# A joined RWKV stage without GpSimd; gate tiles moved out of attention, modulation units into the recurrence

### What is the reference?

```python
z = h @ w_in[i]
z_a, z_b, z_c = split_cols(z, (RWKV_IN_WIDTH, DSA_IN_WIDTH, DIL_IN_WIDTH))
y_a = rwkv7_branch(z_a, tshift_mu[i], rwkv_w0[i], rwkv_w_up[i], ...)   # token shift, decay, recurrence, gate
y_b = dsa_branch(z_b, cos, sin, icos, isin)
y_c = dilated_branch(z_c, cos, sin)
x = x + jnp.concatenate([y_a, y_b, y_c], axis=-1) @ w_out[i]
...
# dilated_branch: three groups joined by a softmax over their lse
alpha = jax.nn.softmax(jnp.stack(lses, axis=2), axis=2)
o = (o * alpha[..., None].astype(o.dtype)).reshape(B, S, DIL_WIDTH)
return o * jax.nn.silu(g)
...
# second block
mod = jax.nn.silu(c) @ w_ada[l] + b_ada[l]
```

### Which lines change?

- The gate's three RWKV tiles (9 to 11) are no longer made during attention. They are made in the joined stage, in one bank with two weight slots, evicted by ScalarE; their token shift is one ScalarE activation and one VectorE operation for each tile, also there. Tile 12 stays in attention.
- The joined stage's three GpSimd multiplications of 128x1536 go to VectorE.
- The twelve modulation units move from the joined stage to the recurrence, with two slots of 1 MB instead of three, their weights in `h`. The side products of the recurrence now stand at two places of a chunk, the units at the third.
- The output projection's ring in the joined stage has two slots instead of three.

```diff
-ADA_ROUNDS, ADA_STRIPS, ADA_SLOTS = 3, 4, 3
+ADA_ROUNDS, ADA_STRIPS, ADA_SLOTS = 3, 4, 2
...
-        side = SideProjection(nc, M, [mixed(j) for j in range(early, N_R)], KT, h, ring, 4, (6, 7))
+        rest = [*range(early, R_G), R_WA]
+        side = SideProjection(nc, M, [mixed(j) for j in rest], KT, h, ring, 4, (6, 7))
...
         @block.sync
         def _(sp):
-            ada.load(sp)
+            gates.load(sp)
             side.load(sp)
...
                 nc.tensor.matmul(ps[:, 3 + i % 4, :], up[w, j * P:(j + 1) * P], z[w, R_WA, :], start=True,
                                  stop=True).then_inc(s["raised"], 1)
+            gates.multiply(pe, KT)
             for g in range(3):
                 for j in range(2):
                     pe.wait_ge(s["diag_ready"], 2 * g + j + 1)
...
-            ada.multiply(pe, ADA_K)
+            gates.multiply(pe, 2 * KT)
             pe.wait_ge(s["inv_norm"], 1)
...
-            ada.multiply(pe, ADA_ROUNDS * ADA_K)
-            pe.wait_ge(s["ada_taken"], ADA_ROUNDS)
+            gates.multiply(pe, gates.products)
             pe.wait_ge(s["combined"], 3)
+            pe.wait_ge(s["gate_raw"], RP)
             side.multiply(pe, side.products // 2)
...
+            act.wait_ge(s["stay_ready"], 1)
+            gates.take(act, 1)
...
+            gates.take(act, 2)
...
+            gates.take(act, 3)
+            for j in range(RP):
+                act.wait_ge(s["gate_raw"], j + 1)
+                nc.scalar.activation(z[:, R_G + j, :], raw[:, R_G + j, 1:S + 1], ACT.Identity,
+                                     scale=stay[:, j:j + 1]).then_inc(s["gate_kept"], 1)
...
-        @block.gpsimd
-        def _(pool):
-            pool.wait_ge(s["scale_ready"], RP)
-            nc.gpsimd.tensor_tensor(k, k, bt[:, :, :], ALU.mult).then_inc(s["k_ready"], 1)
-            pool.wait_ge(s["kk_ready"], RP)
-            pool.wait_ge(s["k_ready"], 1)
-            nc.gpsimd.tensor_tensor(bt[:, :, :], at[:, :, :], rate[:, :, :], ALU.mult).then_inc(s["rated"], 1)
-            pool.wait_ge(s["exps"], 2)
-            pool.wait_ge(s["rated"], 1)
-            nc.gpsimd.tensor_tensor(bt[:, :, :], bt[:, :, :], grow[:, :, :], ALU.mult).then_inc(s["grown"], 1)
-            pool.wait_ge(s["grown"], 1)
...
+            dve.wait_ge(s["scale_ready"], RP)
+            own.mark(V.tensor_tensor(k, k, bt[:, :, :], ALU.mult))
             dve.wait_ge(s["first_ready"], 1)
...
-            ada.take(dve, 0)
...
-            ada.take(dve, 1)
...
-            ada.take(dve, 2)
-            dve.wait_ge(s["k_ready"], 1)
...
+            dve.wait_ge(s["kk_ready"], RP)
+            own.mark(V.tensor_tensor(bt[:, :, :], at[:, :, :], rate[:, :, :], ALU.mult))
...
+            own.mark(V.tensor_tensor(bt[:, :, :], bt[:, :, :], grow[:, :, :], ALU.mult))
+            for j in range(RP):
+                dve.wait_ge(s["gate_kept"], j + 1)
+                own.mark(V.scalar_tensor_tensor(out=z[:, R_G + j, :], in0=raw[:, R_G + j, 0:S],
+                                                scalar=M.cols("mu")[:, R_G + j:R_G + j + 1], in1=z[:, R_G + j, :],
+                                                op0=ALU.mult, op1=ALU.add))
...
                 def _(sp):
-                    side.load(sp)
+                    side.load(sp, 0, 3)
+                    ada.load(sp, 0, units // 2)
+                    side.load(sp, 3)
+                    ada.load(sp, units // 2, units)
...
-                        side.multiply(pe, side.products * (3 * c + 1) // (3 * NCH))
+                        side.multiply(pe, side.products * (2 * c + 1) // (2 * NCH))
                         pe.wait_ge(s["x_ready"], c + 1)
...
-                        side.multiply(pe, side.products * (3 * c + 2) // (3 * NCH))
+                        ada.multiply(pe, units * c // (NCH - 1))
                         pe.wait_ge(s["sa_ready"], c + 1)
```

More of the change, by code:

```diff
@@ L362, in attach, with load @@
         self.s = s
-    def load(self, sp):
-        for i in range(ADA_ROUNDS * ADA_K):
+    def load(self, sp, first, last):
+        for i in range(first, last):
             if i >= ADA_SLOTS:
@@ L400, in attach, with load @@
         self.s = s
-    def load(self, sp):
-        for j, (weights, _) in enumerate(self.tiles):
+    def load(self, sp, first=0, last=None):
+        for j in range(first, len(self.tiles) if last is None else last):
             if j >= self.slots:
                 sp.wait_ge(self.s["side_done"], j - self.slots + 1)
-            sp.dma_start(self.ring[:, j % self.slots], weights).then_inc(self.s["side_landed"][j % self.slots], 16)
+            sp.dma_start(self.ring[:, j % self.slots], self.tiles[j][0]).then_inc(self.s["side_landed"][j % self.slots], 16)
     def multiply(self, pe, upto):
@@ L783, in shift @@
             pool.wait_ge(s["beside"], 3 * late)
-        steps = [(j, i) for j in range(late, N_R) for i in range(2)]
+        steps = [(rest.index(R_WA), i) for i in range(2)]
         def shift_late(dve, s, taken, most):
             for _ in range(most):
-                if not steps or steps[0][0] >= early + taken:
+                if not steps or steps[0][0] >= taken:
                     return
-                j, i = steps.pop(0)
+                n, i = steps.pop(0)
                 if i == 0:
-                    dve.wait_ge(s["side_taken"], j - early + 1)
-                    ins = nc.vector.tensor_tensor(mixed_z[:, j, :], raw[:, j, 0:S], raw[:, j, 1:S + 1], ALU.subtract)
-                else:
-                    dve.wait_ge(s["between"], 2 * (j - late) + 1)
-                    ins = nc.vector.scalar_tensor_tensor(out=mixed_z[:, j, :], in0=mixed_z[:, j, :], scalar=M.cols("mu")[:, j:j + 1],
-                                                         in1=raw[:, j, 1:S + 1], op0=ALU.mult, op1=ALU.add)
+                    dve.wait_ge(s["side_taken"], n + 1)
+                    ins = nc.vector.tensor_tensor(mixed_z[:, R_WA, :], raw[:, R_WA, 0:S], raw[:, R_WA, 1:S + 1], ALU.subtract)
+                else:
+                    dve.wait_ge(s["between"], 1)
+                    ins = nc.vector.scalar_tensor_tensor(out=mixed_z[:, R_WA, :], in0=mixed_z[:, R_WA, :],
+                                                         scalar=M.cols("mu")[:, R_WA:R_WA + 1], in1=raw[:, R_WA, 1:S + 1],
+                                                         op0=ALU.mult, op1=ALU.add)
                 ins.then_inc(s["between"], 1)
@@ L905, in _, with combine_and_prepare @@
                     dve.sem_inc(s["t_ready"], 1)
-def combine_and_prepare(nc, M, dg, od, maxima, sums, y, room, z, at, bt, kt_, bonus, end_decay, up, ada, side, sbt, col):
+def combine_and_prepare(nc, M, dg, od, maxima, sums, y, room, z, at, bt, kt_, bonus, end_decay, up, gates, side, raw, sbt, col):
     ps = M.ps
     r, k, v = z[:, R_R:R_R + 3, :], z[:, R_K:R_K + 3, :], z[:, R_V:R_V + 3, :]
-    keep, lse = sbt("keep", [P, RP]), sbt("lse", [P, 24])
+    keep, lse, stay = sbt("keep", [P, RP]), sbt("lse", [P, 24]), sbt("stay", [P, RP])
     logw, cum, rate, tmp, grow = (sbt(x, [P, RP, S]) for x in ("logw", "cum", "rate", "tmp", "grow"))
@@ L921, in combine_and_prepare @@
                tanh_done=0, raised=0, sig_done=0, kk_made=0, squares=0, normed=0, root=0, inv_norm=0, kk_spread=0,
-               kk_ready=0, log_ready=0, exps=0, scale_ready=0, k_ready=0, rated=0, grown=0, rk_ready=0, rk_summed=0, dve=0,
-               **SideModulation.SEMAPHORES, **SideProjection.SEMAPHORES) as (block, s):
-        ada.attach(s)
+               kk_ready=0, log_ready=0, exps=0, scale_ready=0, rk_ready=0, rk_summed=0, stay_ready=0, gate_raw=0, gate_kept=0,
+               gate_landed=2, gate_done=0, dve=0, **SideProjection.SEMAPHORES) as (block, s):
+        gates.attach(dict(side_landed=s["gate_landed"], side_done=s["gate_done"], side_taken=s["gate_raw"]))
         side.attach(s)
@@ L1007, in _ @@
             own.mark(V.tensor_scalar(keep[:, :], M.cols("k_a"), -1.0, 1.0, ALU.mult, ALU.add))
+            V.tensor_scalar(stay[:, :], M.cols("mu")[:, R_G:R_G + RP], -1.0, 1.0, ALU.mult, ALU.add).then_inc(s["stay_ready"], 1)
             for j in range(RP):
@@ L1060, in _ @@
             own.mark(V.tensor_copy(end_decay[:, :, :], tmp[:, :, CH - 1:S:CH]))
-            dve.wait_ge(s["rated"], 1)
-            own.mark(V.scalar_tensor_tensor(out=at[:, :, :], in0=at[:, :, :], scalar=-1.0, in1=logw[:, :, :],
+            own.step(V.scalar_tensor_tensor(out=at[:, :, :], in0=at[:, :, :], scalar=-1.0, in1=logw[:, :, :],
                                             op0=ALU.mult, op1=ALU.mult))
+            own.mark(V.tensor_tensor(bt[:, :, :], bt[:, :, :], grow[:, :, :], ALU.mult))
[4 more added lines that the diff above has]
+                                                op0=ALU.mult, op1=ALU.add))
             dve.wait_ge(s["rk_summed"], 3)
@@ L1070, with rwkv_branch @@
 EARLY_OUT = 4
-def rwkv_branch(nc, M, x, h, y, raw, z, dg, maxima, sums, up, w_out, w_ada, ada_rows, col):
```

(30 more changed lines are left out.)

### What did one profiled run look like?

One profiled execution on the slowest core, in us unless ns is written; L12 is line 12 of the kernel. 1 busy time (PEld: TensorE's weight loads), 2 busy tenths in 40 slices (PEclk: granted clock), 3 DMA queues, 4 the chain that ended last, 5 costly groups with the idle time before them and its releaser, 6 DMA issues. The chain is left out here.

```text
span 2783.5 us, 44983 instructions
## 1 busy us (share of the span) xinstructions
PE 2380.3 (86%) x19022; PEld 1294.0 (46%) x19022; DVE 1009.4 (36%) x1798; ACT 461.7 (17%) x844; POOL 248.6 (9%) x180
## 2 busy tenths in 40 slices
PE   7979969868989886969778965899699859999998
PEld 3634428633454333844333443796344454444443
DVE  1076675231037666432223543743210141211112
ACT  1011422011002240101212322221100110001000
POOL 0022210000020401000014513000000000000000
PEclk9999979989999997989898975999899959999999
DMA  4112050021202122002101000001122048999996
GB/s 145 50 61 68 9 200 3 21 83 62 98 0 87 49 93 108 18 21 92 38 23 68 23 3 0 3 4 33 49 88 76 30 182 350 422 422 422 422 422 283
DMA packets 55187, 322.49 MB, mean 116 GB/s; under 512 B 6368, under 2 KB 9056, under 8 KB 25184
## 3 DMA queue, kind: packets, MB, share of 16 engines
q1 hardware_dynamic: 55008, 319.92, 29.5%
HBM read 317.80 MB, written 2.10 MB: 115 GB/s over the span
## 5 line engine op out<-in xcount | busy, mean ns | idle before, releaser
L417 PE MATMUL ps<-store,side_ring 128*128 128x512 f32 x912 | 448.1, 624 | 23.1 <-DMA side_ring<-in_w_rwkv 6.1
L417 PEld LDWEIGHTS ps<-store,side_ring 128*128 128x128 f32 x912 | 163.5, 195 | 202.7 <-issue 177.0
L2031 PE MATMUL ps<-expert_ring,xe 128*64 128x512 f32 x1024 | 222.9, 593 | 1.5 <-DVE xe L2092 1.5
L1824 PE MATMUL ps<-store,weight_ring 128*128 128x512 f32 x384 | 167.2, 598 | 15.0 <-DMA weight_ring<-in_w_merge 15.0
L333 PE MATMUL ps<-store,side_ring 128*128 128x512 f32 x384 | 169.8, 605 | 1.9 <-DVE store L299 1.9
L2031 PEld LDWEIGHTS ps<-expert_ring,xe 128*64 128x64 f32 x1024 | 73.7, 137 | 147.9 <-issue 147.9
L487 POOL TENSOR_TENSOR attn_z<-attn_z,tables 128x512 f32<-128x512 f32 x30 | 47.4, 1609 | 960.0 <-PE ps L480 960.0
L1824 PEld LDWEIGHTS ps<-store,weight_ring 128*128 128x128 f32 x384 | 73.7, 192 | 109.1 <-issue 92.7
L333 PEld LDWEIGHTS ps<-store,side_ring 128*128 128x128 f32 x384 | 74.5, 195 | 96.1 <-issue 93.6
L1355 PE MATMUL ps<-store,weight_ring 128*128 128x512 f32 x256 | 112.0, 593 | 1.9 <-DVE store L299 1.9
L2056 PE MATMUL ps<-expert_ring,store 128*64 128x512 f32 x512 | 111.6, 594 | 0.0
(11 more groups left out here) (394 smaller groups left out, 3874.6 us busy)
## 6 DMA issues: line engine op xcount, KB each, us to landing
expert_ring<-in_w_expert SPq DMA_DIRECT2D x192, 1024.0 KB, 15.0
raw<-in_w_ada SPq DMA_DIRECT2D x24, 1024.0 KB, 6.6
side_ring<-in_w_attn SPq DMA_DIRECT2D x34, 512.0 KB, 3.7
side_ring<-in_w_rwkv SPq DMA_DIRECT2D x26, 512.0 KB, 3.6
weight_ring<-in_w_merge SPq DMA_DIRECT2D x8, 1536.0 KB, 6.4
weight_ring<-in_ple_gate SPq DMA_DIRECT2D x16, 512.0 KB, 3.7
side_ring<-in_w_conv SPq DMA_DIRECT2D x12, 512.0 KB, 3.5
weight_ring<-in_w_o SPq DMA_DIRECT2D x8, 512.0 KB, 5.6
```

Of the source, the lines that this page charges most:

```text
L417: ins = self.nc.tensor.matmul(self.ps[:, self.banks[j % banks], :], self.ring[:, j % self.slots, k, :], self.src[:, k, :], start=(k == 0), ...
L1824: last = nc.tensor.matmul(ps[:, 4 * (m % 2) + bank, :], ring[:, m % 2, k, :], src, start=(i == 0 or parts[i - 1][0] != bank), stop=(i == 2 ...
L2031: last = nc.tensor.matmul(ps[w, 2 * ep + half, :], xe[:, ep, k, :], ring[:, unit % SLOTS, k2, S * half:S * half + S], start=(k == 0), stop ...
```

### What were the times without the change?

| what | value |
|---|---|
| median of three runs | 2788.15 us |
| lowest and highest run | 2784.91 and 2790.68 us |
| the profiled execution's own time | 2785.43 us |
| its span in the profile | 2783.5 us |
| TensorE busy | 2380.3 us (86%) |
| VectorE busy | 1009.4 us (36%) |
| ScalarE busy | 461.7 us (17%) |
| GpSimd busy | 248.6 us (9%) |
| matmuls of the side projections (912) | 448.1 us, mean 624 ns |
| 970 to 1000 us, attention: TensorE, VectorE, granted clock | 30.00 us, 18.56 us, 1.00 |
| 1000 to 1070 us, end of attention and joined stage: the same | 44.46 us, 55.99 us, 0.78 |
| 1150 to 1200 us, mostly recurrence: the same | 45.74 us, 16.55 us, 0.93 |

### What did the forecast say?

The prediction took TensorE to bound attention, VectorE the joined stage, and the recurrence to pay for the units: 17 + 8 - 12 = 13 us a layer, 26 us for two, so 2762 us, range 2738 to 2784 us.

### What happened to the run time?

Change in run time: -0.24%.

The changed kernel takes 2777.79 us, the median of 13 runs (2773.53 to 2784.84); the kernel before takes 2783.36 us in 13 runs of its own (2778.26 to 2790.68; the table further up had its first three). The ratio is 0.9976, 95% interval 0.9968 to 0.9985: faster by 0.24%, which is 6.7 us by the ratio and 5.6 us between the medians. The prediction had said 2762 us, 26 us faster. The two profiled executions lie further apart than the medians, 2785.43 against 2775.08 us (spans 2783.5 and 2772.9 us), so what is read from them fits the measured difference only to some 5 us.

A forecast was written before the change was run, and what follows sets the result against it.

The forecast's parts named there:

- Recurrence, said 12 us lost: Recurrence: twelve units of 1.06 us TensorE time, felt 0.53 us in empty slots, wholly in full ones; 12 us lost a layer.
- Landings: Recurrence: waits for 12 MB of weights through two slots, counted as some of the 12 us lost a layer.
- Attention, said 17 us gained: Attention: TensorE sets the pace, 24 of 48 products go, at most 24 us; 17 us gained a layer.
- Joined stage, said 8 us gained: Joined stage: VectorE sets the pace, about 13 us of its losses go, gate products delay; 8 us gained a layer.
- That GpSimd slowed VectorE: Joined stage: three 512-column VectorE multiplications stretched to 8.34 us while GpSimd worked; this loss goes.
- That the last unit held up the output products: Joined stage: VectorE stood 4.56 us for the last modulation unit before the output products; this wait goes.
- their products stand ahead of the spreads that the softmax waits for: Joined stage: TensorE puts eight gate products, 8 us or more, before the spreads the softmax needs.
- The other side: TensorE at half clock longer: attention gains about 3 us, joined stage loses 3, recurrence 15; 2818 us; slower at 0.12.

### Why was the prediction wrong?

The forecast was 26 us gained, 13 us a layer: 17 us in attention and 8 us in the joined stage, less 12 us in the recurrence. Measured are about 6 us, 10 us in the two profiled executions. All three terms had the right sign and all three were too favourable, by 3.3, 1.9 and 3.0 us a layer on average, 8 us a layer together.

- **The main cause of the outcome.** The change gains about 20 us a layer in two stages and gives about 15 us back in a third, the recurrence, because the twelve modulation units stand in its chain: with the units left out the kernel took 2751.06 us instead of 2777.79 us. Moving the units alone, with the new places of the side products that this takes, made the kernel 0.63% slower (2805.36 us; the recurrence grew by 17.3 and 15.7 us, the joined stage fell by 6.1 and 6.2 us). Adding the gate tiles' move brought it back to 1.0008, and taking GpSimd out of the joined stage to 0.9976.
- **Recurrence, said 12 us lost, measured 13.5 and 16.4 us.** The step was that a unit costs TensorE 1.06 us and that the chain feels half of it in an empty slot and all of it in a full one; the side products' new places were put at nothing. In a chunk three results pass between TensorE and VectorE in turn: x, sa and the state. With the units left out the stage fell by 12.5 and 12.0 us, close to the 12.7 us of unit time, but this is partly luck. The side product had left the slot where the units stand, so the first unit there costs 0.47 us and the second 0.86 us. The ten units from the second chunk to the seventh thus add 6.3 us, and these chunks grew by 8.5 and 8.1 us: 1.1 us is TensorE's wait in the fourth chunk for VectorE to empty the units' bank, and 1.2 and 0.8 us a late landing in the seventh. Landings, counted as part of the 12 us, were worth little: with ten of the twelve not loaded the kernel took 2774.13 us instead of 2777.79 us, and the intervals overlap. With no units at all the stage is still 1.0 and 4.4 us longer than before. From x to sa, every second chunk took 1.0 us as no product stood there; now all take 1.6 us. From the state to the next x, every second chunk now holds a product more and takes 4.0 us instead of 3.1 us. From sa to the state the product's leaving gives back only 0.5 us, from 1.9 to 1.4 us. That makes 1.0 us a layer from the second chunk on. The first chunk adds 2.9 us in the second layer, where TensorE waits 2.9 us for the first weights instead of 1.1 us.
- **Attention, said 17 us gained, measured 12.2 and 15.3 us.** The step was that TensorE sets the pace, which had been seen in the late, narrow jobs only. There it does: a job fell from 3.27 to 2.50 us. From the ninth job's maximum to the last one's it went from 43.34 to 33.49 us in the first layer and to 32.79 us in the second. From the first to the ninth, where about 11 of the 24 products were taken out, it went only from 34.74 to 33.97 us and from 38.35 to 35.14 us. In the second layer's fourth to eighth job TensorE's busy time fell from 15.94 to 12.12 us and the time stayed at 17.15 us, of which VectorE is busy 16.15 us before and after (in the first layer the same jobs took 16.65 and 16.55 us): there VectorE sets the pace, and products taken out of TensorE left gaps.
- **Joined stage, said 8 us gained, measured 5.6 and 6.6 us.** That GpSimd slowed VectorE was right: with its three multiplications put back alone the stage took 80.6 us instead of 73.8 and 73.0 us. That the last unit held up the output products was right: the units' removal alone gave 6 us. Of the new gate tiles I feared that their products stand ahead of the spreads that the softmax waits for; that wait is 1.16 us. The step that failed is a thing not looked at: in ScalarE's order the eviction of the second gate tile stands ahead of three exponentials, so VectorE waited 6.51 us for the softmax's exponential. With that eviction put behind the exponentials the kernel took 2765.48 us, 0.9930, and the stage 67.1 and 67.2 us. The page "PSUM — Partial Sum Buffer" of the Trainium skill, section "Engine vs sequencer instructions", says that ScalarE's and VectorE's queues are strictly first in, first out. The trace agrees: ScalarE stood 5.51 us for the gate tile, and for the last 4.1 us of them all three exponentials behind it had their inputs.
- **Net of the gate tiles.** They gain some 14 us a layer in attention and cost 7 us in the joined stage (73.4 us without them, 80.6 us with them, GpSimd working in both). With GpSimd out, 6.3 us of the stage come back with the other order of ScalarE.
- **The other side.** I had put a half-granted clock as the strongest way to a slower kernel. In the joined stage it did not come: the clock there rose from 0.80 and 0.78 to 0.87, with TensorE busy 56.14 of 73.80 us where it had been busy 49.72 of 79.40 us. In attention it came in short stretches. In the first layer's fourth to eighth job the granted clock went from 1.00 to 0.90. In the second layer it was 0.50 from 956.92 to 960.20 us, the lower of its two levels (1.2 and 2.4 GHz), after a job in which TensorE was busy 1.95 of 3.87 us. From the eighth job's maximum to the ninth's it took 5.01 us there and 3.66 us in the first layer. Over all of attention the clock went from 0.95 to 0.93.

What stays open: why the first weights of the recurrence land later in some layers and runs than in others. TensorE's wait for them was 1.1 and 2.9 us in the two layers of the kernel without units.

### What carries over to other kernels?

A gap in a strict chain is worth what it idles, not what the engine looks free: a unit of 1.06 us put into about 0.5 us of idle time moved the chain by 0.47 us, a second one in the same gap by 0.86 us, and with the waits that came with them twelve cost 12 us a layer. When work is put on an engine, read every engine's program order around it: one eviction ahead of three exponentials cost 6.3 us a layer, nearly the 7.2 us that the removal of GpSimd's work brought. A limit read in one part of a loop holds for that part: the late jobs gained from the products taken out, the fourth to eighth next to nothing. And a change of several parts is best read as a ladder, one part at a time, since two gains can hide a loss nearly as large.

### What did the runs show of the hardware?

A VectorE multiplication of 128x512 with both inputs in SBUF lasted 3.90 us while a GpSimd multiplication of 3.68 us ran, against 0.63 us alone; three scans took 6.64 and 6.69 us against 3.45 us. I had seen the slowdown in the rows, but not that one short instruction can wait for the whole of one long one.

A side product of 128x128 by 128x512 (two instructions) took 1.91 us at a granted clock of 0.50 and 1.02 us at 1.00.

Landing waits that the trace lists are not what their removal gives: 4.5 and 5.2 us a layer were listed, and the recurrence without them took 71.7 and 70.6 us instead of 71.6 and 72.9 us. In the seventh chunk, where they showed most, the time from sa to the state fell from 3.90 and 3.55 us to 2.74 us in both layers. In the fourth, where the trace lists 1.78 us for a landing ahead of a weight load, it stayed at 3.85 us: the matmul behind that load waited 0.91 us for VectorE's eviction.
